# Bias, key and page work of a decode step rearranged around its projections

**Profiler page.** How to read it: one execution, slowest core, us unless ns; L and a number is a source line. 1 busy time by engine, 2 the same in 40 slices (tenths; PEclk the granted TensorE clock), 3 DMA queues, 4 the chain that set the end, 5 groups by cost and what they waited for, 6 DMA issues and landing times.

```text
span 3405.9 us, 49512 instructions
## 1 busy us (share of the span) xinstructions
PE 3096.8 (91%) x20055; PEld 2895.7 (85%) x20055; DVE 1262.9 (37%) x1969; ACT 980.8 (29%) x1658; POOL 344.4 (10%) x342
## 2 busy tenths in 40 slices
PE   6999958999999999997789688989689999999998
PEld 5999838789999999996779467777379999999998
DVE  5112752433323323331031567776153332232331
ACT  4221403332201111221331666665042321111110
POOL 0000120000100101000000244443000010000010
PEclk8998969899999999998789789998789999999999
DMA  3110043011111111112210000001321111111113
GB/s 145 62 38 19 1 144 124 26 37 46 47 50 43 47 47 49 41 48 82 95 54 26 1 1 1 2 1 39 112 75 44 43 47 46 44 47 52 43 45 122
DMA packets 63288, 173.35 MB, mean 51 GB/s; under 512 B 7350, under 2 KB 27939, under 8 KB 61875
## 3 DMA queue, kind: packets, MB, share of 16 engines
q1 hardware_dynamic: 50348, 155.23, 13.8%
q10 hardware_dynamic: 12776, 15.85, 1.4%
HBM read 157.25 MB, written 17.99 MB: 51 GB/s over the span
## 4 chain that ended last, share of the span: by engine, by line
PE 70%; DVE 6%; ACT 3%; issue 2%; DVEq 2%; SPq 2%; DMA 1%; POOL 0%; POOLq 0%; ACTq 0%
PE ps L348 57%; PE ps L2326 1%; PE ps L2283 1%; PE ps L2270 1%; PE ps L1818 1%; PE ps L2625 1%; PE ps L2272 1%; PE ps L1411 1%; PE ps L509 1%; SPq L1790 1%; DVE jf L2437 1%; SPq L1789 1%; PE ps L1175 0%; PE ps L1389 0%; DVEq L2192 0%
## 5 line engine op out<-in xcount | busy, mean ns | idle before, releaser
L348 PE MATMUL ps<-h_hi,w_hi 128*128 128x344 f32 x3360 | 725.5, 325 | 49.9 <-DVE h_lo L407 11.9
L348 PE MATMUL ps<-h_lo,w_hi 128*128 128x344 f32 x3360 | 719.8, 323 | 0.0
L348 PE MATMUL ps<-h_hi,w_lo 128*128 128x344 f32 x3360 | 715.2, 322 | 0.0
L348 PEld LDWEIGHTS ps<-h_hi,w_hi 128*128 128x128 f32 x3360 | 572.6, 190 | 55.7 <-issue 44.6
L348 PEld LDWEIGHTS ps<-h_lo,w_hi 128*128 128x128 f32 x3360 | 575.5, 191 | 0.0
L348 PEld LDWEIGHTS ps<-h_hi,w_lo 128*128 128x128 f32 x3360 | 565.5, 190 | 0.0
L300 DVE TENSOR_TENSOR w_lo<-w_raw,w_hi 128x1024 fp32r<-128x1024 f32 (+1 forms) x202 | 303.4, 1503 | 290.0 <-ACT w_hi L294 289.8
L294 ACT ACTIVATE w_hi<-w_raw 128x1024 fp32r<-128x1024 f32 (+1 forms) x202 | 208.6, 1033 | 522.1 <-PE ps L348 455.0
L1611 POOL TENSOR_TENSOR f_silu<-f_silu,nb_r 128x1032 f32<-128x1032 f32 x44 | 107.3, 2439 | 1760.3 <-ACT f_silu L1575 1760.3
L1533 DVE TENSOR_TENSOR xT<-xT,ps 128x1032 f32 (+1 forms) x64 | 78.6, 1229 | 447.2 <-PE ps L348 447.2
L348 PE MATMUL ps<-hid_hi,w_hi 128*128 128x344 f32 x1056 | 224.0, 321 | 0.0
(11 more groups left out here) (494 smaller groups left out, 3725.0 us busy)
## 6 DMA issues: line engine op xcount, KB each, us to landing
w_raw<-w_gu SPq DMA_DIRECT2D x88, 512.0 KB, 3.5
w_raw<-w_dn SPq DMA_DIRECT2D x32, 448.0 KB, 3.2
w_raw<-w_a SPq DMA_DIRECT2D x27, 512.0 KB, 3.5
xT<-xT SPq DMA_DIRECT2D x2, 4128.0 KB, 15.1
w_raw<-w_o SPq DMA_DIRECT2D x16, 512.0 KB, 3.5
w_raw<-w_dn SPq DMA_DIRECT2D x16, 512.0 KB, 3.5
pages<-cmp SPq DMA_DIRECT2D x64, 128.0 KB, 2.4
w_raw<-w_b SPq DMA_DIRECT2D x9, 512.0 KB, 3.5
```

The source lines that it names most:

```text
L348: mm = pe.matmul(ps[:, 3 * slot + c, 0:cut], w[:, slot, k * P:(k + 1) * P], a[:, k, c * cut:(c + 1) * cut], start=(k == 0 and w is w_hi an ...
```

**Old kernel.**

- three runs: 3394.83, 3399.64, 3406.80 us (median 3399.64)
- profiled execution: 3407.68 us, span 3405.9 us
- TensorE busy, share of the span: 3096.8 us, 91%
- VectorE, ScalarE, GpSimd busy: 1262.9, 980.8, 344.4 us
- granted TensorE clock: 0.937
- stretch 1579 to 1606 (bias): TensorE busy, clock: 15.31 of 27 us, 0.62
- stretch 1606 to 1618 (key norm): TensorE busy, clock: 5.47 of 12 us, 0.86
- stretch 1618 to 1652 (constant, transposes, first hidden layer): 24.23 of 34 us, 0.55
- stretch 1652 to 1716 (pages): 55.86 of 64 us, 0.95
- page transfers, issue to landing: 2.4 us median, 64 of 128 KB

**Task.**

```python
# layer 0: memory queries are normed, then attend to 256 memory tokens
q = rmsnorm(pm.reshape(b, s, MEM_HEADS, HEAD_DIM), g_q)
mix = sigmoid(o) * h                              # output gate of the mLSTM
# after layer 0: shared keys and values
kv = (rmsnorm(x, g_kv) @ w_kv).reshape(b, s, 3, 2, NSA_KV_HEADS, HEAD_DIM)
cmp, slc, win = kv[:, :, 0], (rmsnorm(k), v), (rmsnorm(k), v)
# compression, for the prompt's rows and for the paged rows of each sample
pe = jnp.einsum('pcd,cpdh->ch', pos_enc, w1)
pre = (b1 + pe)[None, None, :, None, :]
for r in range(r_n):
    pre = pre + jnp.einsum('bnucgd,cudh->bncgh', seg[:, r:r + nc], w1r[:, r])
out = jnp.einsum('bncgh,chd->bncgd', jax.nn.gelu(pre), w2) + b2[None, None, :, None, :]
# every sparse-attention logit gets a relative-position bias
bias = jnp.transpose(table[rel_bucket(dist)], (0, 2, 3, 1))
```

**Change tried.** The memory-query norm runs as a hook between the six output-gate tiles. The bias tables are built as hooks between the six key/value tiles, and their transfers are issued by ScalarE. The constant of the compression is computed as two more columns of the prompt's hidden layer, in a third group. The copies into that layer's input go from ScalarE to VectorE and stand ahead of the key norm; value transposes stand ahead of it and inside the hidden layer; the store of the keys comes later. Pages of samples 3, 5 and 7 are fetched by ScalarE's queue, between its copies. The output is stored in eight slices. Three fences fall away.

```diff
-            seg_act(act, "a_o", evac, first=True, chain=False)
+            seg_act(act, "a_o", evac, first=True, chain=False, hook=lambda i: hq_act(act, i))
+        def hq_act(act, i):
+            b = hn_base["act"]
+            if i == 0:
+                for t in range(2):
+                    act.activation(hq_sq[:, t, :], mix[:, 6 + t, :], ACT.Square).then_inc(hn_sq, 1)
+            elif i < 5:
+                act.wait_ge(hq_p, i)
+                out, sums = hq_cuts((i - 1) // 2, (i - 1) % 2)
+                act.activation(out, sums, ACT.Ln, bias=eps_c[:, 0:1], scale=1.0 / HD).then_inc(hq_l, 1)
+            if i == 4:
+                act.drain()
+                for t in range(2):
+                    act.activation(hq_rt[:, t, :], hq_rt[:, t, :], ACT.Exp, scale=-0.5).then_inc(hn_rt, 1)
+                hn_base["act"] += 2
...
+        def bias_act(act, i):
+            if i == 0:
+                act.wait_ge(tile_done, segs["kv"][0] + 1)
+                act.dma_start(oh[:, :], A["oh"][:, 0:16 * P]).then_inc(b_ld, 16)
...
+            if i == 1:
+                act.wait_ge(b_pe, 1)
+                act.activation(line[:, :], ps[0:NH, 6, 0:384], ACT.Copy).then_inc(b_ac, 1)
+                act.wait_ge(b_ac, 1)
+                act.dma_start(scratch.ap(), line[:, :]).then_inc(b_dm, 16)
+                act.wait_ge(b_pe, 2)
...
+        def bias_pe(pe, i):
+            if i == 1:
+                pe.wait_ge(b_ld, 16 * 5)
+                pe.wait_ge(b_br, 1)
+                pe.wait_ge(n_rt, n_at[2] + 1)
+                pe.matmul(ps[0:NH, 6, 0:384], tab[:, :], oh_t[:, :], start=True, stop=True).then_inc(b_pe, 1)
...
+            if i >= 3:
+                pe.wait_ge(b_dm, 32)
+                pe.wait_ge(b_ac, i - 1)
+                pe.wait_ge(b_br, i - 2)
+                for r in range(2):
+                    q = 2 * (i - 3) + r
+                    mm = pe.matmul(ps[:, 6 + r, :], anti[:, :], braw[:, 2 * q:2 * q + 2, :], start=True, stop=True)
+                mm.then_inc(b_pe, 1)
...
         def keys_dve(dve):
+            for c in range(2):
+                for g in range(2):
+                    for t in range(2):
+                        ins = dve.tensor_copy(xp[64 * t:64 * t + 64, 0, c, g, :, :],
+                                              mix[64 * g:64 * g + 64, c, t:SEQ:2].rearrange("p (m v) -> p v m", v=8))
+                    ins.then_inc(z_x, 1)
+            dve.memset(xp[:, 0, :, 2, :, :], 0.0)
+            dve.drain()
+            dve.wait_ge(z_pt, 32)
+            dve.tensor_copy(xp[:, 0, :, 2, :, 0:2], posT[:, :, :].rearrange("p c (m v) -> p c v m", v=8)).then_inc(z_x, 1)
...
         def keys_pe(pe):
+            turn_v(pe, 0)
             hnorm_pe(pe, 2, CH, 3, kn_sq)
...
-            for c in range(2):
-                for u in range(16):
-                    mm = pe.matmul(ps[:, 0, 400 + c:401 + c], w1[:, c, u, :], posT[:, c, u:u + 1], start=(u == 0), stop=(u == 15))
-            mm.then_inc(z_pe0, 1)
...
         def cmp_pages_sp(sp):
-            sp.wait_ge(z_ld, 96)
-            for b in range(NB):
+            sp.wait_ge(z_pt, 32)
+            for b in (0, 1, 2, 4, 6):
                 if b >= 2:
                     sp.wait_ge(z_t, 4 * (b - 1))
                 for pg in range(8):
...
+                    cmp_page(sp, b, pg)
...
+                ng = 2 * ns if q else 3
...
+                        if 0 < q < NQ - 1 and u % 4 == 3:
                             turn(q + 1, 4 * c + u // 4)
+                        if q == 0 and c == 1 and u % 4 == 3:
+                            turn(1, u // 4)
                     mm.then_inc(z_h, 1)
+                    if q == 0 and c == 0:
+                        turn_v(pe, 1)
+                if q == 0:
+                    for k in range(4, 8):
+                        turn(1, k)
...
             for q in range(NQ):
                 gelu_in(q)
                 for k in range(4):
                     copies(q + 2, k)
+                    if q + 2 < NQ:
+                        for pg in (2 * k, 2 * k + 1):
+                            cmp_page(act, 2 * q + 3, pg)
                 gelu_out(q)
...
+        def store_y(sp):
+            T0 = segs["dn12"][0]
+            for i in range(KC):
+                sp.wait_ge(tile_free, T0 + i + 1)
+                sp.dma_start(O["o_y"][:, i, :], xT[:, i, :]).then_inc(sw_o, 16)
```

More of the change, by code:

```diff
@@ L1339, in evac, with hq_cuts, hq_pe, hq_dve @@
                 dve.tensor_tensor(mix[:, i, :], mix[:, i, :], o_sg[:, b, :], ALU.mult).then_inc(tile_free, 1)
-            seg_dve(dve, "a_o", evac, first=True, chain=False)
+            seg_dve(dve, "a_o", evac, first=True, chain=False, hook=lambda i: hq_dve(dve, i))
+        hq_p, hq_l = sem("hq_p"), sem("hq_l")
+        def hq_cuts(t, part):
+            lo, hi = ((0, 2), (2, 3))[part]
+            return hq_rt[:, t, lo * CH:hi * CH].rearrange("p (c t) -> p c t", c=hi - lo), ps[:, 6:6 + hi - lo, 0:CH]
+        def hq_act(act, i):
[12 more added lines that the diff above has]
+                hn_base["act"] += 2
+        def hq_pe(pe, i):
+            if not 1 <= i < 5:
+                return
+            t, part = (i - 1) // 2, (i - 1) % 2
+            pe.wait_ge(hn_sq, hn_base["pe"] + t + 1)
+            if i > 1:
+                pe.wait_ge(hq_l, i - 1)
+            for c in ((0, 1), (2,))[part]:
+                mm = pe.matmul(ps[:, 6 + c % 2, 0:CH], C("pairs"), hq_sq[:, t, c * CH:(c + 1) * CH], start=True,
+                               stop=True)
+            mm.then_inc(hq_p, 1)
+            if part == 1:
+                pe.sem_inc(hn_ss, 1)
+            if i == 4:
+                hn_base["pe"] += 2
+        def hq_dve(dve, i):
+            if i == 4:
+                hnorm_dve(dve, lambda t: mix[:, 6 + t, :], lambda t: mix[:, 6 + t, :], 2, N,
+                          lambda t: G("g_mem_q", 0), hq_rt)
         b2 = a2 + 32768
@@ L1665, in step @@
         cko = place("cko", [64, 9, P], at=arena + 24 * N)
-        o_at = [h_at + 12288]
-        oh = pack(o_at, "oh", [33, 16 * P + 384])
+        oh = place("oh", [33, 16 * P], at=arena + 24 * N)
+        o_at = [a2]
+        braw = pack(o_at, "braw", [P, NH, 256])
+        oh_t = pack(o_at, "oh_t", [33, 384])
         tab = pack(o_at, "tab", [33, NH])
@@ L1670, in step @@
         anti = pack(o_at, "anti", [P, P])
-        braw = place("braw", [P, NH, 256], at=h_at)
+        assert o_at[0] <= a2 + 4 * (2 * SEQ + 2 * NT * P)
         scratch = nc.dram_tensor("line_dram", (NH, 384), F32)
@@ L1679, in evac @@
                 rooted_dve(dve, 2, mix[:, i, :], slot)
[L1680 to L1699, removed]
-            for u in range(16):
[L1701 to L1721, removed]
+            seg_dve(dve, "kv", evac, chain=False, hook=lambda i: bias_dve(dve, i))
@@ new lines, in bias_act @@
+        def bias_act(act, i):
+            if i == 0:
+                act.wait_ge(tile_done, segs["kv"][0] + 1)
+                act.dma_start(oh[:, :], A["oh"][:, 0:16 * P]).then_inc(b_ld, 16)
+                act.dma_start(oh_t[:, :], A["oh"][:, 16 * P:]).then_inc(b_ld, 16)
+                act.dma_start(tab[0:32, :], A["table"]).then_inc(b_ld, 16)
+                act.dma_start(anti[:, :], A["anti"]).then_inc(b_ld, 16)
+                act.dma_start(blk[64:80, :], A["blocks"]).then_inc(b_ld, 16)
+            if i == 1:
[4 more added lines that the diff above has]
+                act.wait_ge(b_pe, 2)
+                act.activation(cbias[:, :, :], ps[:, 7, 0:16 * NH].rearrange("p (u h) -> p h u", h=NH),
+                               ACT.Copy).then_inc(b_ac, 1)
+            if i == 2:
+                act.wait_ge(b_dm, 16)
+                act.dma_start(braw[:, :, :], bass.AP(tensor=scratch, offset=0,
+                                                     ap=[[1, P], [384, NH], [1, 256]])).then_inc(b_dm, 16)
+            if i >= 3:
+                q = 2 * (i - 3)
+                act.wait_ge(b_pe, i)
+                act.activation(bias[:, 2 * q:2 * q + 2, :], ps[:, 6, :].rearrange("p (h c) -> p h c", h=2),
+                               ACT.Copy).then_inc(b_ac, 1)
@@ new lines, in bias_dve @@
+        def bias_dve(dve, i):
+            if i == 0:
+                dve.memset(tab[32:33, :], NEG).then_inc(b_br, 1)
+            if i >= 3:
+                q = 2 * (i - 3) + 1
+                dve.wait_ge(b_pe, i)
+                dve.tensor_copy(bias[:, 2 * q:2 * q + 2, :],
+                                ps[:, 7, :].rearrange("p (h c) -> p h c", h=2)).then_inc(b_br, 1)
+        def bias_pe(pe, i):
[4 more added lines that the diff above has]
+                pe.matmul(ps[0:NH, 6, 0:384], tab[:, :], oh_t[:, :], start=True, stop=True).then_inc(b_pe, 1)
+                for u in range(16):
+                    mm = pe.matmul(ps[:, 7, u * NH:(u + 1) * NH], oh[:, u * P:(u + 1) * P], tab[:, :], start=True,
+                                   stop=True)
+                mm.then_inc(b_pe, 1)
+            if i >= 3:
```

(161 more changed lines are left out.)

**Effect.** The kernel now needs 1.2% less time.

The changed kernel takes 3358.59 us (median of four runs, 3356.49 to 3368.57), the kernel before beside it 3403.22 us (3394.83 to 3407.39). The ratio is 0.9878, with an interval of 0.9849 to 0.9907, or 32 to 51 us less.

A forecast was written before the change was run, and what follows sets the result against it. Where the change acts, TensorE was taken not to be the limit but to wait for transfers, ScalarE and SyncE's issues. Terms 7 + 16 + 17 - 12 + 7 = 35 us off 3399.6 gave 3364 us, range 3342 to 3386.

The forecast's parts named there:

- Bias between the tiles: Key/value projection's end to key norm, 28.7 us: only matmuls (about 11 us) and last copies (about 2) remain, about 16 gained.
- Keys: Ahead of the first hidden layer, about 26 us: work moves under the norm, layer about 9 us longer, about 17 gained.
- Memory-query norm: First square to first attention scores, 12.9 us: moves between output-gate tiles, sums and a fence stay, about 7 us gained.
- Pages: Page fetches, samples 4 to 7: ScalarE's wait for hidden layer and GELU inputs, three 24 us cycles, 12 us lost.
- The feared price of ScalarE's issues: Page fetches: each costs ScalarE three times SyncE's 1.22 us, 24 times, 59 us more, 3423 us; chance of slower 0.03.
- Store in slices: Kernel's end: the final transfer of 11.2 us becomes one slice of about 3.5 us, about 7 us gained.

**Why the prediction was right, and where a step missed.**

The forecast of 3364 us, in a range of 3342 to 3386, was met with 3358.59 us. The main cause is the stretch between the key/value projection and the first hidden layer with the first sample's pages: it was a chain of transfers, matmuls and copies, each waiting for the last, and the change took much of it off the chain, 35.6 of the 48.2 us by which the two traces differ. With the bias tables put back behind the projection the kernel took 3374.39 us, with the constant's one-column matmuls put back 3369.31 us, and with the input copies put back on ScalarE 3366.63 us: 15.8, 10.7 and 8.0 us more than 3358.59, and in the traces their stretches grew by 14.1, 10.5 and 7.3 us.

- **Bias between the tiles, about 16 us forecast.** Confirmed: 18.0 us from the kernel before to the changed one by the two traces; 14.1 us in the trace and 15.8 us in the median come back when it is undone. The projection with its last copies became 10.7 us longer, where 11 and 2 were forecast. The round trip through DRAM lies under projection tiles, and the matmuls ran warm: the 32 instructions of the small table took 3.67 us between tiles, at a granted clock of 1.00 (2.4 GHz), against 7.0 us in the old stage, behind 6.75 us without a matmul, at 0.50 (1.2 GHz). The Trainium skill, in "TensorE: Matmul & The Clock Gate", section "What's actually happening", says that the throttled clock is the default and that activity releases it; the two clocks of the trace agree.
- **Keys, about 17 us forecast.** Confirmed: 18.7 us from fence to first turned pages by the two traces. Undone one at a time, the constant and the copies are worth 10.5 and 7.3 us in this stretch, 17.8 together. The first hidden layer with its three groups became 7.9 us longer, where 9 were forecast. Bias and keys together gained 35.6 us by the two traces, net of 1.1 us more in the unchanged feed-forward layer ahead of them; 33 were forecast.
- **Memory-query norm, about 7 us forecast.** The two traces show 7.1 us. Put back as a stage it cost 9.0 us in its stretch. Of the gain, 1.8 us went back in the attention: it now starts with a table load of 1.28 us that had been paid in the old stage. The Trainium skill, in "ScalarE: Activation LUTs", section "What ACT_TABLE_LOAD costs", gives about 1283 ns for one load, and the 1.28 us agree; the 2.66 us that it gives for a whole switch do not, as the next instruction starts 1.30 us after the load's start.
- **Pages, 12 us loss forecast: the step that missed.** The loss was 16.1 us. For ScalarE's part the mechanism and the size were as forecast: its queue is in order, so its fetches wait for a hidden layer and its GELU inputs. A cycle (eight pages fetched between copies, their landing, the rest of a hidden layer, the next GELU inputs) took 24.1, 24.4 and 23.6 us where 24 were forecast, 72.0 us together. The same work, from the second sample pair's first page transposes to the second layer, took 59.0 us before, so 13.0 us were lost here. With all pages on SyncE again the stretch fell from 87.3 to 74.0 us and the kernel to 3347.52 us. What the forecast put at nothing is the wait ahead of the first cycle, which grew by 3.1 us, from 12.1 to 15.2 us: SyncE's first pages for that sample came 1.8 to 2.3 us apart, and not at the 1.22 us that the forecast used. They did so while the key store, moved beside them, ran; that the store is the cause was not tested. When SyncE fetches all pages this wait is 15.7 us. The feared price of ScalarE's issues did not come: its pages follow each other in 1.2 us too. The Trainium skill, in "DMA: Bandwidth & Descriptors", section "Issuing engines are not separate DMA queues", says that several issuing engines save only the sequencer's time; no run here shows this by itself, as ScalarE's waits made the two queues slower than one, 87.3 against 74.0 us.
- **Store in slices, about 7 us forecast.** The tail went from 11.7 to 3.1 us; put back as one transfer, it cost 8.5 us. The last slice landed in 2.6 us, where 3.5 were taken for it.

By the traces these terms make -35.2 us for -35 forecast, as larger gains at the bias, the keys and the store cancel the larger loss at the pages; that the sum fits so closely is luck. The medians differ by 44.6 us and the traces by 48.2 us. What lies beyond 35.2 us is not explained by the change: 9.9 us of the two traces lie ahead of the first output-gate matmul, where both run the same code, and 2.8 us from the next projection on. The first output-gate matmul came anywhere from 490.9 to 503.1 us in the traces; whether a part of these 9.9 us belongs to the change stays open.

**What to carry to other kernels.**

Work that needs little of each engine and long transfers belongs between the tiles of a dense projection: here it cost 10.7 us there, 9.6 of them its matmuls at a granted clock of 1.00. Before transfers are split over a second engine's queue, look at what stands in front of them in that engine's stream: an engine that waits for results can issue only after each of them, and a queue that does nothing else may be faster alone, as it was here by 13.3 us in the stretch. When a chain is shortened, read what ends it next; here the compression's own weights, loaded behind the fence, release the first hidden layer.

**What was not expected of the hardware.**

SyncE's loads of a page number in front of each issue grew from 0.28 us to as much as 1.30 us while the store of 3096 KB ran beside them, and the pages' interval from 1.22 to 2.26 us. The coincidence shows in the changed kernel and in all six variants, with longest loads of 1.28 to 1.48 us. Beside the compression's weight transfers, a little earlier in the changed kernel, most of these loads took 0.26 to 0.28 us and the longest 0.73 us. The store was not moved alone, so whether it is the cause, and what in the load grows, stays open.
